# Context gates moved behind expert 1, and expert 2's down matrix loaded ahead into the space of the context's states

**Trace summary.** How to read it: one execution, slowest core, us unless ns; L and a number is a source line. 1 busy time by engine, 2 the same in 40 slices (tenths; PEclk the granted TensorE clock), 3 DMA queues, 4 the chain that set the end, 5 groups by cost and what they waited for, 6 DMA issues and landing times. The chain is left out here.

```text
span 1734.4 us, 28343 instructions
## 1 busy us (share of the span) xinstructions
PE 1421.8 (82%) x12299; PEld 942.9 (54%) x12299; DVE 668.0 (39%) x1804; ACT 229.9 (13%) x466; POOL 63.5 (4%) x90
## 2 busy tenths in 40 slices
PE   7999788899778987679999999998877566666664
PEld 6545456566545654468866855887444333333332
DVE  3523455122224433313856732433264333333223
ACT  2421331110011111022100121222010000000000
POOL 1300100000000000020100100000000000000000
PEclk9999899999889998889999999998979888888888
DMA  9778579999999999864232143232789999999995
GB/s 340 233 283 339 174 277 421 417 419 416 421 410 419 416 416 425 358 219 146 97 110 97 54 164 110 98 130 76 293 332 427 425 427 427 427 427 427 427 427 235
DMA packets 108939, 528.52 MB, mean 305 GB/s; under 512 B 16552, under 2 KB 35184, under 8 KB 84240
## 3 DMA queue, kind: packets, MB, share of 16 engines
q1 hardware_dynamic: 104448, 522.70, 75.1%
q0 software_dynamic: 1936, 3.92, 1.0%
q10 hardware_dynamic: 2432, 0.10, 0.1%
HBM read 525.64 MB, written 1.06 MB: 304 GB/s over the span
## 5 line engine op out<-in xcount | busy, mean ns | idle before, releaser
L1380 PE MATMUL ps<-weight_ring,e_xT 128*32 128x256 f32 x3456 | 256.0, 461 | 173.9 <-DMA weight_ring<-in_w_up_dram 100.5
L1380 PEld LDWEIGHTS ps<-weight_ring,e_xT 128*32 128x32 f32 x3456 | 142.7, 132 | 285.1 <-issue 241.6
L1638 DVE TENSOR_TENSOR e_g<-e_act_g,ps 128x128 f32<-128x128 f32 x64 | 24.9, 389 | 277.1 <-ACT e_act_g L1464 276.0
L1405 PE MATMUL ps<-weight_ring,e_gT 128*32 128x256 f32 x1728 | 105.6, 385 | 5.4 <-DVE e_gT L1642 4.1
L1464 ACT ACTIVATE e_act_g<-ps 128x128 f32<-128x128 f32 x64 | 17.7, 277 | 632.3 <-PE ps L1380 617.6
L1636 DVE TENSOR_TENSOR e_act_g<-e_act_g,ps 128x128 f32<-128x128 f32 x32 | 9.2, 287 | 237.6 <-ACT e_act_g L1464 237.5
L1380 PE MATMUL ps<-e_third,e_xT 128*32 128x256 f32 x640 | 53.2, 505 | 44.4 <-DMA e_third<-in_w_up_dram 44.4
L1405 PEld LDWEIGHTS ps<-weight_ring,e_gT 128*32 128x32 f32 x1728 | 52.0, 110 | 51.3 <-issue 19.0
L990 PE MATMUL ps<-e_nT,e_ctx_w 128*128 128x256 f32 x320 | 73.4, 389 | 6.0 <-DVE e_ctx_gcols L1091 2.6
L1361 PE MATMUL ps<-e_y,e_GwT 32*128 32x256 f32 x1024 | 74.3, 404 | 2.2 <-DVE e_y L1668 1.6
L1353 PE MATMUL ps<-e_n,e_Gt 128*32 128x256 f32 x1056 | 71.9, 389 | 4.2 <-DVE e_y L1668 2.3
(11 more groups left out here) (517 smaller groups left out, 1963.6 us busy)
## 6 DMA issues: line engine op xcount, KB each, us to landing
weight_ring<-in_expert_w_dram SPq DMA_DIRECT2D x96, 2048.0 KB, 20.5
weight_ring<-in_w_in_dram SPq DMA_DIRECT2D x26, 2048.0 KB, 8.7
weight_ring<-in_w_down_dram SPq DMA_DIRECT2D x22, 2048.0 KB, 39.5
weight_ring<-in_w_gate_dram SPq DMA_DIRECT2D x22, 2048.0 KB, 33.5
weight_ring<-in_w_up_dram SPq DMA_DIRECT2D x22, 2048.0 KB, 38.1
weight_ring<-in_w_ada_dram SPq DMA_DIRECT2D x12, 2048.0 KB, 9.2
e_third<-in_w_gate_dram SPq DMA_DIRECT2D x10, 2048.0 KB, 33.4
e_third<-in_w_up_dram SPq DMA_DIRECT2D x10, 2048.0 KB, 38.0
```

What stands on the lines that cost most here:

```text
L1380: mm = pe.matmul(ps[32 * j:32 * j + 32, 4, 0:256].rearrange("p (w f) -> p w f", w=2), xT[:, k, :], w13[:, :, k, j * P:(j + 1) * P], start= ...
L1405: mm = pe.matmul(ps[32 * m:32 * m + 32, 5, 0:256], gT[:, j, :], w2[:, j, m * 256:(m + 1) * 256], start=(j == 0), stop=(j == KF - 1))
L1638: dve.tensor_tensor(g[:], spread(act_g[:]), spread(ps[:, 4, P:2 * P]), ALU.mult).then_inc(s_g, 1)
```

**Timings so far.**

| | before |
|---|---|
| time, median of 3 runs | 1736.52 us (1734.2 to 1745.67) |
| time of the profiled execution | 1736.1 us |
| its span | 1734.4 us |
| TensorE matmul busy | 1421.8 us, 82% |
| VectorE busy | 668.0 us, 39% |
| ScalarE busy | 229.9 us, 13% |
| moved by DMA | 528.52 MB, mean 305 GB/s |
| mean granted TensorE clock | 0.915 of full speed |

**Computes.**

```python
def hier_moe(n, w_grp, b_grp, w_exp, b_exp, w1, w3, w2):
    ...
    def expert_block(args):
        toks, e = args
        xb = x[toks]
        hb = jax.nn.silu(xb @ w1[e]) * (xb @ w3[e])
        return hb @ w2[e]
    ...
```

```python
def token_mixer(h_lat, h_ctx, w_in, b_in, lb, ...):
    p_ctx = jnp.split(h_ctx @ w_in + b_in, SEG_OFFSETS[:-1], axis=-1)
    ...
    o_ctx, hs_f, hs_b = hgrn_core(p_ctx[0], p_ctx[1], p_ctx[2], p_ctx[3], lb, s0, s0)
    r_ctx, ms_f, ms_b = mlstm_core(p_ctx[5], p_ctx[6], p_ctx[7], p_ctx[8], p_ctx[9],
                                   conv_w, conv_b, m0, m0, False)

def mlstm_core(hq, hk, hv, hi, hf, conv_w, conv_b, st_f, st_b, grid):
    ...
    li = hi.astype(f32).transpose(0, 2, 1)
    lf = jax.nn.log_sigmoid(hf.astype(f32)).transpose(0, 2, 1)
    ...
```

**Patch.** Five things change, all in experts 1.

- TensorE does the context's gates and the projection of context group 0 after expert 1's down products, not after expert 0's. The slot rows stay where they were. ScalarE's and VectorE's parts of that work move by one expert, too.
- Expert 2's down matrix is loaded into `c.SC`, the space in which the context's states are stored later. That load is issued at the begin, after the row of the final norm and before any load of expert 2, and waits for nothing.
- The queue therefore doesn't wait for expert 0's down products.
- The two state tensors `ctx_S` and `ctx_C` become views of one tensor of 4104 elements per partition, of which the down matrix takes 4096.
- The block table of VectorE is computed at step 4 instead of step 0.

```diff
--- before.py
+++ after.py
@@ -783,7 +783,7 @@
              [("hf", (j // 4, 2 * (j % 4))) for j in range(8)]
     cols = [O_MQ + 512, O_MQ + 768] + [O_MV + 256 * a for a in range(4)] + [O_HV + 256 * a for a in range(4)] + \
            [O_HF + 256 * j for j in range(8)]
-    STEP = (0, 3, 5, 6, 8, 9, 11, 12, 14, 15, 16, 18, 19, 21, 22, 24, 25, 27)
+    STEP = (1, 3, 5, 6, 8, 9, 11, 12, 14, 15, 16, 18, 19, 21, 22, 24, 25, 27)
     at_step = {s: g for g, s in enumerate(STEP)}
     early = {3: [("gate_cols", 0)]}
     for g, (kind, a) in enumerate(groups):
@@ -995,13 +995,13 @@
             mm.then_inc(s_fill[6 + j], 1)
 
     def act_early(act, i):
-        if i == 1:
+        if i == 2:
             act.wait_ge(s_az, 1)
             c.ach(act, act.activation(az, az, ACT.Exp, scale=-1.0))
             act.activation(az, az, ACT.Ln, bias=1.0).then_inc(s_ln, 1)
             act.wait_ge(s_lb, 1)
             act.activation(lbl[:], lbl[:], ACT.Exp).then_inc(s_lbe, 1)
-        if i == 2:
+        if i == 3:
             act.wait_ge(s_mend, 1)
             for d in range(2):
                 act.activation(LF[:, d, :], LI[:, d, :], ACT.Exp, bias=nmend[:, d, :]).then_inc(s_ex, 1)
@@ -1057,7 +1057,7 @@
     def dve_step(dve, i):
         link = lambda ins: c.vch(dve, ins)
         rev = lambda v, d: v[:, ::-1] if d else v
-        if i == 0:
+        if i == 1:
             dve.wait_ge(s_rows, 2)
             dve.scalar_tensor_tensor(az, LF, -1.0, LF, ALU.mult, ALU.max).then_inc(s_az, 1)
             link(dve.tensor_scalar(LF, LF, 0.0, None, ALU.min))
@@ -1252,6 +1252,8 @@
                     sp.wait_ge(s_up, done)
                 load_one(c, sp, sems, u, 0, W, e, third)
                 load_one(c, sp, sems, u, 1, W, e, third)
+                if x is not None and isinstance(done, int) and done == 1:
+                    return
                 if done is not None:
                     sp.wait_ge(s_down, done)
                 load_one(c, sp, sems, u, 2, W, e, third)
@@ -1265,6 +1267,8 @@
             if x is not None:
                 x.sp_late(sp)
             sp.dma_start(frow[:], t[w["fg"]].rearrange("(o d) -> o d", o=1).to_broadcast([P, D])).then_inc(s_frow, 16)
+            if x is not None:
+                sp.dma_start(c.SC[:, 0:KF * D], W[2][0, 2].rearrange("(p k) f -> p (k f)", k=KF)).then_inc(sems[2], 16)
             for i in range(2, STATIC):
                 load_expert(i % SETS, bass.ds(i, 1), i - SETS + 1 if i >= SETS else None)
                 if x is not None:
@@ -1370,6 +1374,8 @@
                 w13 = here[:, 0:2, :].rearrange("p w (k f) -> p w k f", k=KD)
                 w2 = here[:, 2, :].rearrange("p (k f) -> p k f", k=KF)
                 known = isinstance(i, int)
+                if x is not None and known and i == 2:
+                    w2 = c.SC[:, 0:KF * D].rearrange("p (k f) -> p k f", k=KF)
 
                 pe.wait_ge(s_xT, i + 1)
                 pe.wait_ge(s_g, i + 1)
@@ -1381,7 +1387,7 @@
                                        xT[:, k, :], w13[:, :, k, j * P:(j + 1) * P],
                                        start=(k == 0), stop=(k == KD - 1))
                 mm.then_inc(s_up, 1)
-                first = known and i == 0
+                first, second = known and i == 0, known and i == 1
                 if first:
                     if x is not None:
                         x.pe_taken(pe)
@@ -1394,7 +1400,7 @@
                 if not first:
                     pe.wait_ge(s_Gw, i + 1)
                     combine()
-                    if x is not None and known:
+                    if x is not None and known and not second:
                         x.pe_main(pe, i)
 
                 pe.wait_ge(s_gT, i + 1)
@@ -1410,12 +1416,11 @@
                     for v in range(8):
                         mm = pe.matmul(ps[:, 6 + v // 4, (v % 4) * P:(v % 4 + 1) * P], wide[:, v, :], c.ident[:], start=True, stop=True)
                     mm.then_inc(s_rows, 1)
-                    if x is not None:
-                        x.pe_early(pe, i)
-                        pe.wait_ge(s_rtk, 2)
-                        x.pe_gates(pe)
-                        x.pe_moves(pe)
-                        x.pe_main(pe, i)
+                if x is not None and second:
+                    pe.wait_ge(s_rtk, 2)
+                    x.pe_gates(pe)
+                    x.pe_moves(pe)
+                    x.pe_main(pe, i)
 
             for i in range(STATIC):
                 expert(i, i // SETS, i % SETS)
@@ -1469,12 +1474,13 @@
                     act.wait_ge(s_comb, i + 1)
                     act.activation(y[:], ps[:, 5, 0:256], ACT.Copy).then_inc(s_y, 1)
 
-                if mod is None and known and i == 0:
+                second = known and i == 1
+                if x is not None and second:
                     take_y()
                     x.act_gates(act)
                 if x is not None and known:
                     x.act_main(act, i)
-                if mod is None and not (known and i == 0):
+                if mod is None and not second:
                     take_y()
 
             for i in range(STATIC):
@@ -1610,13 +1616,15 @@
             link(dve.tensor_scalar(slot[:], slot[:], -float(SLOTS), None, ALU.add))
 
             link(dve.tensor_copy(sp_[:], ip_i[:]))
-            def rows_and_table():
+            def rows():
                 dve.wait_ge(s_rows, 1)
                 if x is not None:
                     x.dve_start(dve)
                 dve.tensor_copy(srow[:], ps[:, 6, :].rearrange("p (a n) -> p a n", a=2)).then_inc(s_rtk, 1)
                 dve.tensor_copy(wrow[:], ps[:, 7, :].rearrange("p (a n) -> p a n", a=2)).then_inc(s_rtk, 1)
                 dve.wait_ge(s_rtk, 2)
+
+            def block_table():
                 link(dve.tensor_tensor(cmp[:], ibx[0:1, :, None].to_broadcast([1, MAXBLK - NE, NE]),
                                        cum[0:1, None, :].to_broadcast([1, MAXBLK - NE, NE]), ALU.is_ge))
                 link(dve.tensor_reduce(eid[:], cmp[:], AX_X, ALU.add))
@@ -1652,7 +1660,7 @@
                 ins.then_inc(s_Gt, 1)
 
                 if isinstance(i, int) and i == 0:
-                    rows_and_table()
+                    rows()
                 dve.wait_ge(s_comb, i + 1)
                 step(VO - 3, dve.scalar_tensor_tensor(GwT[:], srow[:, 0, :], sp_[:, 0:1], wrow[:, 0, :], ALU.is_equal, ALU.mult))
                 step(VO - 2, dve.scalar_tensor_tensor(Gw2[:], srow[:, 1, :], sp_[:, 0:1], wrow[:, 1, :], ALU.is_equal, ALU.mult))
@@ -1663,6 +1671,8 @@
                 step(VO, dve.tensor_scalar(sp_[:], sp_[:], float(SLOTS), None, ALU.add))
                 if x is not None and isinstance(i, int):
                     x.dve_step(dve, i)
+                if isinstance(i, int) and i == 4:
+                    block_table()
                 if mod is not None:
                     dve.wait_ge(s_down, i + 1)
                     dve.tensor_tensor(y[:], ps[:, 5, 0:256], gate_m[:], ALU.mult).then_inc(s_y, 1)
@@ -2479,8 +2489,9 @@
         c = setup(nc, stack)
         mixer1(c, t, mod)
         with ExitStack() as st:
-            c.S = st.enter_context(nc.sbuf_tensor("ctx_S", [P, 2, D], F32))
-            c.C = st.enter_context(nc.sbuf_tensor("ctx_C", [P, 2, MH, MDV + 1], F32))
+            c.SC = st.enter_context(nc.sbuf_tensor("ctx_states", [P, 2 * D + 2 * MH * (MDV + 1)], F32))
+            c.S = c.SC[:, 0:2 * D].rearrange("p (d n) -> p d n", d=2)
+            c.C = c.SC[:, 2 * D:].rearrange("p (d a n) -> p d a n", d=2, a=MH)
             c.mctx = st.enter_context(nc.sbuf_tensor("ctx_m", [MH, 2, 1], F32))
             c.lb, c.oml = (st.enter_context(nc.sbuf_tensor(n, [P, 2, HH], F32)) for n in ("hg_low", "hg_span"))
             moe(c, t, dict(EXPERTS_1, sets=2, gains=GAIN, sems=c.s_e1, late=(0, 1), context=True), False)
```

**Forecast.** The prediction took experts 1 to be bound by the weight stream. About 12 us of closed standstill less 2.5 us of new pause gave 9.5 us, so 1736.5 - 9.5 = 1727 us, range 1721.5 to 1734.

**After the run.** The edit hardly moved the run time (-0.29%).

Over 22 runs of each, the kernel after the change took 1737.01 us (1732.58 to 1743.06) and the kernel before 1742.49 us (1734.2 to 1747.52). The ratio is 0.9971, with a 95% interval of 0.9959 to 0.9983. That is a gain of 1742.49 x 0.0029 = 5.1 us (3.0 to 7.1), where 9.5 us were forecast. The level moved too: the forecast started from 1736.5 us, the median of three runs, while 22 runs put the kernel before at 1742.5 us.

The account below looks back on a forecast made before the run.

Parts of the forecast that it names:

- 9.5 us were forecast: First expert stage: about 12 us of closed weight-stream standstill less 2.5 us of new pause, all reaching the end.
- what is given back: Gates and projection, 16 us, now precede expert 2's up products; the new stream pause there was put at 2.5 us.
- What bounds the stage: Experts 1: the weight stream, DMA full at 418 GB/s from 400 to 560 us, TensorE busy 134 of 160 us.
- The main cause of the gain: Expert 1's up products no longer wait for gates and projection; expert 3's loads release near 231 us, closing about 12 us.
- The stream should pause there for 2 to 3 us: Between expert 3's loads ending near 250 us and expert 2's up products near 254 us; the context's 1 MB partly fills it.
- since the stream stays full afterwards and TensorE has room: Rest of the expert stage: no further pause, so all 9.5 us saved should reach the end.
- The strongest way to the other side: Early in the stage, late gates hold up experts 2 to 4; pauses exceed the 12 us saved, ending near 1740 us.

**Why the prediction was wrong: the way was right, and what is given back was undersized.**

- **What bounds the stage was right.** The forecast said that the stream of expert weights sets the length of the first expert stage, so that only its pauses can be saved. In all six profiled kernels the stage, less the time lost in pauses, took 525.7 to 527.3 us. To within 1.6 us, each pause removed or added came out at the end of the stage, whose length varied by 14 us.
- **The main cause of the gain was right.** Before the change TensorE did the context's gates and first projection ahead of expert 1's up products, and the loads of expert 3 waited for those; the stream stood still for about 12 us. With the gates and the projection moved behind expert 1's down products and no load ahead, the kernel took 1734.49 us against 1741.44, a ratio of 0.9959 (0.9943 to 0.9975); the whole change measured 0.9971 (0.9959 to 0.9983). With the load of expert 2's down matrix ahead alone the ratio was 0.9997 (0.998 to 1.0014). So the move of the gates and the projection is what gains, and the further buffer for the down matrix brings nothing measurable: while the queue waited for expert 0's down products, it still had two up matrices on their way. Both kernels with the move also compute VectorE's block table at a later step. That was not timed alone; in the kernel before the table lay between 229.24 and 231.6 us on VectorE, while TensorE was in the gates and waited for none of it.
- **The first step that failed is "The stream should pause there for 2 to 3 us".** The gates and the projection lie between expert 1's down and expert 2's up products in the new order, and expert 4's loads wait for the latter. The pause lost 5.5 us in the profiled execution. Counted from the stage's first load, the forecast let those up products end at 63.7 us (254 - 190.3). They ended at 65.2 us, since the gates and the projection took 17.2 us instead of the 16 read from the old trace: the projection alone took 10.04 us where it had taken 7.17, with the granted clock at 0.50 of full speed from 246 to 250 us, while the gates' first matmuls took 3.62 instead of 5.31. In the kernel with that load left out, the same order of work met the full clock: the gates and the projection took 14.4 us, the up products ended at 62.3 us, and the pause lost 2.3 us. In a third execution (the whole change, with step 3's context work behind expert 3's down products) they ended at 65.4 us and the pause lost 5.4 us. There the projection took 8.62 us, and expert 1's up products had begun 1.7 us later than in the second execution, behind expert 0's, which took 6.54 us instead of 4.98 (granted clock 0.50 against 0.80 from 214 to 218 us). The load ahead has no part in this: in all three executions 20.7 MB had moved 60 us after the stage's first load (345 GB/s), and the stream had run dry. What differs is when the loads behind it were released, and that goes with the clock that TensorE's work ahead of them was granted.
- **That the pause did take 2.3 us once is in part luck.** The up products then ended 1.4 us sooner than forecast. Ending at the forecast's own 63.7 us they would have left a longer pause, as the trace after the change shows two things that were in no term: a load takes time to begin (the context's load was issued at 256.00 us, and 0 GB/s moved from 256 to 257 us, 148 from 257 to 258), and the stream was down to 98 GB/s from 253 to 254 us, 58.6 us after the stage's first load, where the forecast had it full to 59.7.
- **The second step that failed is "since the stream stays full afterwards and TensorE has room".** There was a second pause two experts later, and it lost 5.5 us. At step 3 TensorE does the gate columns, the key transposes and a projection ahead of expert 3's down products, and the queue, which issues strictly in order, holds expert 5's down matrix for those. Before the change the stream was so late that its backlog covered this; the stream that no longer pauses has no backlog left. Those down products were not themselves held up by the change: they began 92.5 us after the stage's first load before (282.82 - 190.31) and 93.0 us after it (287.35 - 194.37), though TensorE then waited 2.66 us for the exponentials that the gate columns need and that had moved one expert later with the gates. With step 3's context work put behind the down products too, the kernel took 1731.29 us, a ratio of 0.9943, 4.9 us better than the change (with intervals that overlap), and this pause was gone from the trace.
- **Where the expected gain went, in one line:** the change removed 13.6 us of standstill and two new pauses took 11.0 back (with a slow slice of 0.5 us at a context load in the old trace, 14.1 against 11.0 us). That is 3.1 us, and the stage was 2.4 us shorter in those two executions; over all runs it was 5.1 us. Single executions differ by that much: in the traces of the new order the first pause alone varies between 2.3 and 5.5 us. The old standstill varies as well: with the old order and only the load ahead, which gains nothing, the projection took 10.10 us and the pauses lost 17.3 us, against 7.17 and 14.1 in the trace that the forecast was read from. That trace had a mean granted clock of 0.915, the highest of the 24 runs of the kernel before for which the clock is on record, so it shows the old standstill at its short end. With the gates left where the change puts them and the first two context projections moved one step later, the pauses shrank to 2.3 us in all and the kernel took 1729.22 us, a ratio of 0.9929.
- **The strongest way to the other side was real, but too small.** It was said that the late gates might hold up experts 2 to 4 by more than the 12 us saved. They did hold up the loads behind them, but the pauses behind the gates and at step 3 came to 11.0 us at the most seen, and to less than what was saved.
- **The level.** The forecast of 1727 us started from 1736.5 us, the median of three runs; 22 runs gave 1742.5. Even with the right gain of 5.1 us it would have said 1731.4 us, where 1737.0 was measured; from the right level, the forecast gain of 9.5 us would have given 1733.0 us. Either miss alone would have stayed inside the stated 1721.5 to 1734 us; both together did not. A gain of half a per cent is smaller than what three runs leave open in the level. The level goes with the granted clock: of the 23 runs of the kernel before beside the experiments, the slowest had a mean of 0.901 and took 1745.9 us, and the two at 0.915 took 1735.85 and 1736.0 us.

Two statements of the Trainium skill bear on this. "DMA engines do not wait on semaphores — any semaphore wait happens on the issuing sequencer before dispatch" (the Trainium skill, "DMA: Bandwidth & Descriptors", section "Anatomy of one DMA — SWDGE (gpsimd) path", where the sentence is on DMA engines in general). By that, where one sequencer issues in order, one held load holds every load behind it, and the trace agrees: the SyncE queue's longest wait was 20.1 us, for down products, and expert 5's down matrix, a context piece and expert 6's matrices all stood behind it. The SyncE queue's waits in the kernel after the change, from 235 to 300 us (line, whom it waited for, total us, times, longest us):

```profile
SPq L152 <- PE ps L1411: 29.6, 4, 20.1
SPq L152 <- PE ps L1386: 19.7, 4, 11.7
SPq L847 <- PE ps L990: 16.7, 1, 16.7
```

The other statement is on the clock. With the gates behind expert 1's down products, TensorE waits twice for ScalarE, and the granted clock then fell to 1.2 GHz in one execution and stayed at 2.4 GHz in another. The Trainium skill, "TensorE: Matmul & The Clock Gate", section "Part 1: The HAM clock gate (the "warmup" mystery)", says that the number of matmuls run at the slow clock at a kernel's start varies from run to run for one and the same kernel. No run here shows that for the start. For the middle of a kernel the traces show something like it: the same 32 matmuls took 7.17, 8.62 and 10.04 us in single executions of three kernels whose order of work up to there is the same.

**What to carry to other kernels.**

Where a stream of loads bounds a stage and one queue issues it in order, write down for each load which product it waits for, and compare that product's time with the end of the backlog. Moving work off one such product puts it in front of the next, and in the stage shown here all of what was saved would have lasted only if every later one had come before the backlog ran out. What gained here was to put side work behind the last product that a load waits for, or to spread it so that no single gap between two releases was much longer than the transfers in flight. A further buffer brought nothing, as the stream had not run dry at the wait that it removed.

**What the runs showed of the hardware that was not expected.**

The same block of 32 matmuls of 128x256 in float32 took 7.17 us at a granted clock of 1.00 and 10.04 us where the clock was at 0.50 for the slice of 246 to 250 us, behind two idle times, of 0.61 and 1.15 us, on either side of 1.89 us of small matmuls. The same two idle times stand ahead of the block that ran at 1.00, so they alone do not decide it. In a stage that the stream bounds such a difference can reach the end, as the block stands between two releases of loads: expert 2's up products ended 25.35 us after the start of expert 1's in the first of these executions (226.93 to 252.28 us) and 28.22 us in the other (231.34 to 259.56).
